# A mixture-of-experts layer: one sum row per token in DRAM in place of four rows per token

**Profile.** The page is one execution under the profiler, slowest core; times in us unless marked ns, Lnnn a source line. Parts: engine busy times, 40 slices in busy tenths (PEclk is TensorE's granted clock), DMA queues, the critical chain, the costliest instruction groups (busy, mean ns, idle before and its releaser), DMA issues.

```text
span 1675.9 us, 28012 instructions
## 1 busy us (share of the span) xinstructions
PE 1579.8 (94%) x10337; PEld 1275.9 (76%) x10338; DVE 1346.2 (80%) x1188; ACT 1069.5 (64%) x1011; POOL 313.4 (19%) x223
## 2 busy tenths in 40 slices
PE   5989899896989999999999999999999999999994
PEld 5666667674878788888888888888888888888883
DVE  5545546364579999999999999999999999999984
ACT  5534252434357777777777777777777777777772
POOL 6200000000000122212222222222121223121222
PEclk9999999998979999999999999999999999999997
DMA  6701011002469999999999999999999999999899
GB/s 191 252 28 38 27 39 40 27 2 88 168 239 387 358 365 366 369 369 363 354 374 357 375 377 365 353 367 364 365 364 361 352 364 364 362 370 371 343 329 207
DMA packets 100717, 467.26 MB, mean 279 GB/s; under 512 B 12695, under 2 KB 39351, under 8 KB 51376
## 3 DMA queue, kind: packets, MB, share of 16 engines
q1 hardware_dynamic: 86032, 429.65, 67.5%
q0 software_dynamic: 14624, 36.74, 7.1%
HBM read 454.84 MB, written 28.31 MB: 288 GB/s over the span
## 4 chain that ended last, share of the span: by engine, by line
PE 70%; DMA 3%; DVE 1%; issue 1%; ACT 0%; PEld 0%; POOL 0%; DVEq 0%; ACTq 0%; POOLq 0%; PEldq 0%
PE psum L1887 28%; PE psum L1890 14%; PE psum L1915 13%; PE psum L1920 6%; PE psum L1293 3%; DMA x<-expert_rows 2%; PE psum L1877 2%; PE psum L1867 2%; PE psum L1903 1%; PE psum L1857 1%; PE psum L1309 0%; DVE w_pieces_lo L1696 0%; DMA xg<-h_rows,gath_i 0%; ACT w_pieces_hi L1561 0%; PE psum L1301 0%
## 5 line engine op out<-in xcount | busy, mean ns | idle before, releaser
L1696 DVE TENSOR_TENSOR w_pieces_lo<-w_pieces,w_pieces_hi 128x2048 fp32r<-128x2048 f32 x384 | 870.9, 2288 | 78.5 <-ACT w_pieces_hi L1561 77.4
L1561 ACT ACTIVATE w_pieces_hi<-w_pieces 128x2048 fp32r<-128x2048 f32 x384 | 736.5, 1919 | 279.4 <-PE psum L1890 204.0
L1887 PE MATMUL psum<-w_pieces_hi,xh 128*128 128x512 f32 x1024 | 292.3, 407 | 0.5 <-DVE xl L1707 0.5
L1887 PE MATMUL psum<-w_pieces_hi,xl 128*128 128x512 f32 x1024 | 276.0, 391 | 0.0
L1890 PE MATMUL psum<-w_pieces_lo,xh 128*128 128x512 f32 x1024 | 275.7, 391 | 0.0
L1887 PEld LDWEIGHTS psum<-w_pieces_hi,xl 128*128 128x128 f32 x1024 | 192.8, 188 | 43.0
L1890 PEld LDWEIGHTS psum<-w_pieces_lo,xh 128*128 128x128 f32 x1024 | 192.3, 188 | 42.7
L1887 PEld LDWEIGHTS psum<-w_pieces_hi,xh 128*128 128x128 f32 x1024 | 181.6, 190 | 41.9 <-issue 11.8
L1515 POOL DMA_INDIRECT expert_rows<-ys,this_i x30 | 152.2, 5072 | 246.6 <-issue 246.6
L1915 PE MATMUL psum<-w_pieces_hi,ah 128*128 128x512 f32 x512 | 160.8, 395 | 0.0
L1915 PE MATMUL psum<-w_pieces_hi,al 128*128 128x512 f32 x512 | 158.2, 390 | 0.0
(11 more groups left out here) (363 smaller groups left out, 1945.4 us busy)
## 6 DMA issues: line engine op xcount, KB each, us to landing
w_pieces<-in_mlp_w SPq DMA_DIRECT2D x384, 1024.0 KB, 7.0
w_raw<-in_w_in SPq DMA_DIRECT2D x26, 512.0 KB, 3.9
expert_rows<-o_t POOLq DMA_DIRECT2D x4, 2048.0 KB, 14.2
x<-expert_rows POOLq DMA_DIRECT2D x16, 512.0 KB, 9.4
w_pieces<-in_w_out SPq DMA_DIRECT2D x8, 512.0 KB, 9.2
chunk_work<-in_x SPq DMA_DIRECT2D x4, 512.0 KB, 5.7
x<-in_x SPq DMA_DIRECT2D x4, 512.0 KB, 13.8
h_rows<-w_pieces POOLq DMA_DIRECT2D x4, 512.0 KB, 3.0
```

The costliest lines, as they stand in the source:

```text
L1561: nc.scalar.activation(hi[:, p % RING], raw[:, raw_slot(b, p)].rearrange("p r n -> p (r n)"), ACT.Copy).then_inc(s_hi, 1)
L1696: nc.vector.tensor_tensor(lo[:, p % RING], raw[:, raw_slot(b, p)].rearrange("p r n -> p (r n)"), hi[:, p % RING].bitcast(F32), ALU.subtrac ...
L1887: nc.tensor.matmul(bank(up_bank(b) + c), a[:, k, :], hi[:, p % RING, c * 512:(c + 1) * 512], start=False, stop=False)
```

**Timings so far.**

| | us |
|---|---|
| median of 3 runs | 1679.34 (1678.71 to 1679.82) |
| the profiled execution, its span | 1675.9 |
| TensorE matmul busy | 1579.8 (94%) |
| VectorE busy | 1346.2 (80%) |
| ScalarE busy | 1069.5 (64%) |
| GpSimd busy | 313.4 (19%) |
| chain that ended last: TensorE | 70% of the span |
| chain that ended last: DMA `x<-expert_rows` | 2% of the span |
| moved by DMA | 467.26 MB |

**Computes.**

```python
def moe_ffn(h, ...):
    logits = (xf @ router_w + router_b)
    top_val, top_idx = lax.top_k(logits, TOP_K)          # TOP_K = 4, N_EXPERTS = 32
    gates = jax.nn.softmax(top_val, axis=-1)
    ...
    def block(args):                                     # one expert's rows
        gu = xb @ mlp1_w[e] + mlp1_b[e]                  # 1024 -> 2048
        gate, up = gu[..., ::2], gu[..., 1::2]
        gate = jnp.minimum(gate, 7.0); up = jnp.clip(up, -7.0, 7.0)
        return ((up + 1.0) * gate * jax.nn.sigmoid(1.702 * gate)) @ mlp2_w[e] + mlp2_b[e]
    y = y * row_gate[:, None]
    out = jnp.zeros((T + 1, D)).at[row_tok].add(y)[:T]

def reference(...):
    ...
    x = x + concatenate([o_da, o_rw]) @ w_out            # called x2 below
    h = rmsnorm(x, ffn_norm_w)
    x = x + moe_ffn(h, ...)
    return rmsnorm(x, final_norm_w)
```

**Change tried.**

`expert_rows` is replaced by `sum_rows` with one row for each token. The routing stage stores x2 there. In the loop GpSimd gathers the current sums of an expert's tokens into `old`, which is the first tile of `x`, adds them to `ys`, and scatters the sum to the same rows. After the loop four plain loads bring `sum_rows` (2 MB) back into `x`. The zero filling in the front goes (a memset and four stores of 2 MB), and so do the three VectorE operations of the routing stage that numbered a token's four rows.

```diff
-        y_dram = nc.dram_tensor("expert_rows", (4 * S, D), F32, kind="Internal").ap()
+        sum_dram = nc.dram_tensor("sum_rows", (S, D), F32, kind="Internal").ap()
...
-        nc.gpsimd.memset(blank, 0.0).then_inc(s_blank, 1)
-        pool.wait_ge(s_blank, 1)
-        for n in range(4):
-            nc.gpsimd.dma_start(g["y_dram"][n * S:(n + 1) * S, :].rearrange("(a p) n -> p a n", p=P),
-                                blank.rearrange("p (a n) -> p a n", a=1).to_broadcast([P, S // P, D])).then_inc(s_blanked, 16)
-        pool.wait_ge(s_blanked, 64)
...
             if t == NT - 1:
                 pool.wait_ge(s_acc, NT)
                 g["zero_rows"]()
+            pool.wait_ge(s_x2, t + 1)
+            nc.gpsimd.dma_start(g["sum_dram"][t * P:(t + 1) * P, :], x[:, t, :]).then_inc(g["s_kept"], 16)
             pool.wait_ge(s_h2, t + 1)
             nc.gpsimd.dma_start(g["h2_dram"][t * P:(t + 1) * P, :], h2[:, t, :]).then_inc(s_store, 16)
...
-        chain(nc.vector.tensor_scalar(r1[:, 12:16], con("token"), 4.0, -BIG - 1.0, ALU.mult, ALU.add))
...
-        chain(nc.vector.tensor_tensor_scan(which[:].rearrange("p t e -> p (t e)"), con("firsts"), mask.rearrange("p t e -> p (t e)"),
-                                           0.0, ALU.mult, ALU.add))
-        nc.vector.tensor_tensor(info[:, :, 0:EXPERTS, 1], which[:], r1[:, 12:16].rearrange("p (t a) -> p t a", a=1).to_broadcast([P, NT, EXPERTS]),
-                                ALU.add)
...
+    old = x[:, 0, :]
...
+        def gather_old(r, e):
+            pool.wait_ge(s_this, r * SCATTERED + (e + 1))
+            pool.sem_inc(s_part, 1)
+            nc.gpsimd.indirect_dma_start(old, None, sum_dram, bass.IndirectOffsetOnAxis(this_i[:, 0:1], 0),
+                                         bounds_check=S - 1, oob_is_err=False).then_inc(s_old, 16)
+
         def scatter(r, e):
-            pool.wait_ge(s_this, r * SCATTERED + (e + 1))
             pool.wait_ge(s_y, r * EXPERTS + (e + 2))
+            pool.wait_ge(s_old, (r * SCATTERED + e) * 16 + 16)
             pool.sem_inc(s_part, 1)
-            nc.gpsimd.indirect_dma_start(g["y_dram"], bass.IndirectOffsetOnAxis(this_i[:, 0:1], 0), ys[:], None,
-                                         bounds_check=4 * S - 1, oob_is_err=False).then_inc(s_scat, 16)
+            nc.gpsimd.tensor_tensor(ys[:], ys[:], old, ALU.add).then_inc(s_new, 1)
+            pool.wait_ge(s_new, r * SCATTERED + (e + 1))
+            pool.sem_inc(s_part, 1)
+            nc.gpsimd.indirect_dma_start(sum_dram, bass.IndirectOffsetOnAxis(this_i[:, 0:1], 0), ys[:], None,
+                                         bounds_check=S - 1, oob_is_err=False).then_inc(s_scat, 16)
             pool.wait_ge(s_scat, (r * SCATTERED + e) * 16 + 16)
             pool.sem_inc(s_stored, 1)
...
             with pool.Fori(2, EXPERTS) as b:
                 prepare(r, b - 2)
+                gather_old(r, b - 2)
                 gather(r, b + 1)
                 scatter(r, b - 2)
...
-            for k in range(4):
-                for t in LAST_ROWS:
-                    if k:
-                        pool.wait_ge(s_row[t], (r * 4 + k) * 16)
-                        pool.sem_inc(s_part, 1)
-                    nc.gpsimd.dma_start(x[:, t, :], rows_v[t, :, k, :], accum_op=ALU.add).then_inc(s_row[t], 16)
+            for t in LAST_ROWS:
+                nc.gpsimd.dma_start(x[:, t, :], sum_v[t]).then_inc(s_row[t], 16)
...
             for n, t in enumerate(LAST_ROWS):
                 dve.wait_ge(s_hot, r * NT + (n + 1))
-                dve.wait_ge(s_row[t], r * 64 + 64)
+                dve.wait_ge(s_row[t], r * 16 + 16)
                 nc.vector.tensor_tensor(x[:, t, :], psum[...], x[:, t, :], ALU.add).then_inc(s_add, 1)
```

More of the change, by code:

```diff
@@ L82, in constant_tables @@
         "center": (p == c) - same / CH,
-        "firsts": np.broadcast_to(np.arange(NT * EXPERTS)[None, :] % EXPERTS != 0, (P, NT * EXPERTS)),
         "reset": np.broadcast_to(t % CH != 0, (P, S)),
@@ L160, in build_program @@
         with ExitStack() as st:
-            front(nc, d, sb, sem, st, dict(cst=cst, cols=cols, stat=stat, o_t=o_t, y_dram=y_dram), con, ident, psum, bank)
+            front(nc, d, sb, sem, st, dict(cst=cst, cols=cols, stat=stat, o_t=o_t), con, ident, psum, bank)
         x = sb(top, "x", [P, NT, D])
@@ L168, in build_program @@
             s_raw, s_gath = [sem(f"piece_loaded{p}") for p in range(RAW)], sem("rows_gathered")
-            g = dict(x=x, stat=stat, o_t=o_t, rank=rank, info=info, flags=flags, h2_dram=h2_dram, y_dram=y_dram,
+            g = dict(x=x, stat=stat, o_t=o_t, rank=rank, info=info, flags=flags, h2_dram=h2_dram, sum_dram=sum_dram, s_kept=sem("x2_kept"),
                      raw=raw, bias=bias, down_b=down_b, turned=turned, s_raw=s_raw, s_gath=s_gath, s_gates_copied=sem("gates_turned_copied"))
@@ L224, in front @@
     s_rest, s_part_out = sem("less_and_masks_ready"), sem("own_parts_copied")
-    s_blank, s_blanked = sem("blank_rows_ready"), sem("expert_rows_blanked")
     PE = Steps(sem("mix_tensor_steps"), MIX_PE)
@@ L284, in front @@
     ang, turns, taken = qr, kro, sc[:, 0, :]
-    blank = o_t[:, 2:4, :].rearrange("p k s -> p (k s)")
     w_v = d["w_in"][0].rearrange("(k p) n -> p k n", p=P)
@@ L749, in _ @@
             dve.wait_ge(PE.sem, PE.reached(j, "o_turn"))
-            if j == 2:
-                dve.wait_ge(s_blanked, 64)
             nc.vector.tensor_scalar(o_t[:, j, :], bank(6), cols[:, first + HEADS * NPAR:first + 1 + HEADS * NPAR], 1.0 - LAM_INIT,
@@ L1090, in output_and_route @@
     hidden = carve(P, NT, EXPERTS)
-    which = carve(P, NT, EXPERTS)
     eg = carve(P, NT, EXPERTS)
@@ L1381, in experts @@
     rank, info, flags, raw, bias, s_raw = (g[k] for k in ("rank", "info", "flags", "raw", "bias", "s_raw"))
-    x, stat, o_t, y_dram, down_b, turned = (g[k] for k in ("x", "stat", "o_t", "y_dram", "down_b", "turned"))
+    x, stat, o_t, sum_dram, down_b, turned = (g[k] for k in ("x", "stat", "o_t", "sum_dram", "down_b", "turned"))
     hi = sb(st, "w_pieces_hi", [P, RING, 2 * D], F32R)
@@ L1410, in experts @@
     s_blank = sem("gates_blanked")
-    s_row = [sem(f"rows_added{t}") for t in range(NT)]
+    s_row = [sem(f"sums_loaded{t}") for t in range(NT)]
     s_fw, s_add, s_ss, s_sd, s_rs, s_o, s_out = (sem(n) for n in ("final_w_loaded", "sums_ready", "x3_squared", "x3_deviation", "x3_rstd",
                                                                   "out_ready", "out_stored"))
-    s_sel31, s_wiped = sem("last_selected"), sem("expert_rows_wiped")
+    s_sel31, s_wiped = sem("last_selected"), sem("sums_kept_again")
+    s_old, s_new = sem("old_rows_gathered"), sem("rows_summed")
     sel_t = [xh[:, 4 * n:4 * n + 4, :].rearrange("p a b -> p (a b)") for n in range(2)]
@@ L1419, in experts @@
     gate_last = [tab[:, e, 2:3] for e in (EXPERTS - 2, EXPERTS - 1)]
-    rows_v = y_dram.rearrange("(t p k) n -> t p k n", p=P, k=4)
+    sum_v = sum_dram.rearrange("(t p) n -> t p n", p=P)
     last_banks = {0: 6, 3: 2, 1: 0, 2: 4}
@@ L1491, in _ @@
         pool.wait_ge(s_z, 1)
+        pool.wait_ge(g["s_kept"], 16 * NT)
         pool.sem_inc(s_stored, 1)
@@ L1507, in prepare @@
             pool.sem_inc(s_part, 1)
-            nc.gpsimd.tensor_copy(this_i[:], tab[:, bass.ds(e, 1), 1:2].rearrange("p a c -> p (a c)"))
+            nc.gpsimd.tensor_copy(this_i[:], tab[:, bass.ds(e, 1), 0:1].rearrange("p a c -> p (a c)"))
             nc.gpsimd.tensor_copy(this_g[:], tab[:, bass.ds(e, 1), 2:3].rearrange("p a c -> p (a c)")).then_inc(s_this, 1)
+        def gather_old(r, e):
[3 more added lines that the diff above has]
+                                         bounds_check=S - 1, oob_is_err=False).then_inc(s_old, 16)
         def scatter(r, e):
-            pool.wait_ge(s_this, r * SCATTERED + (e + 1))
             pool.wait_ge(s_y, r * EXPERTS + (e + 2))
+            pool.wait_ge(s_old, (r * SCATTERED + e) * 16 + 16)
             pool.sem_inc(s_part, 1)
-            nc.gpsimd.indirect_dma_start(g["y_dram"], bass.IndirectOffsetOnAxis(this_i[:, 0:1], 0), ys[:], None,
-                                         bounds_check=4 * S - 1, oob_is_err=False).then_inc(s_scat, 16)
+            nc.gpsimd.tensor_tensor(ys[:], ys[:], old, ALU.add).then_inc(s_new, 1)
[3 more added lines that the diff above has]
+                                         bounds_check=S - 1, oob_is_err=False).then_inc(s_scat, 16)
             pool.wait_ge(s_scat, (r * SCATTERED + e) * 16 + 16)
@@ L1543, in again @@
             pool.sem_inc(s_part, 1)
-            for n in range(4):
-                nc.gpsimd.dma_start(y_dram[n * S:(n + 1) * S, :].rearrange("(a p) n -> p a n", p=P),
-                                    xg[:].rearrange("p (a n) -> p a n", a=1).to_broadcast([P, S // P, D])).then_inc(s_wiped, 16)
+            for t in range(NT):
+                nc.gpsimd.dma_start(sum_v[t], x[:, t, :]).then_inc(s_wiped, 16)
             pool.wait_ge(s_wiped, r * 64)
```

**After the run.** New time over old: 1.0065, so slower.

The changed kernel takes 1690.60 us (median of 5 runs, 1686.26 to 1692.47), the kernel before 1679.82 us (5 runs, 1678.71 to 1680.41). The ratio is 1.0065 with a 95% interval from 1.0054 to 1.0076: it is slower by 0.65%. The profiled execution has a span of 1690.4 us, 14.5 us more than the 1675.9 us of before.

A forecast was written before the change was run, and what follows sets the result against it. TensorE was taken to set the loop's pace, while the end waited for accumulating loads. Savings of 10.2, 0.3 and 0.4 us, with nothing for front or loop, summed to about 10.9 us: 1668.4 us, range 1664.0 to 1673.0.

The forecast's parts named there:

- The end: Final additions after the loop: four plain loads replace sixteen dependent accumulating ones; 10.2 us less, then 0.3 us more saved.
- The first term: At the end: VectorE's first final addition starts near 1649.1 us, when its matmuls are done, 10.2 us less.
- the second: At the end: the remaining final additions no longer follow one another by landings, 0.3 us less.
- The routing stage: Ahead of the loop: three VectorE operations removed, estimated at 0.4 us less.
- The blank rows of the front: Front: 8 MB of blank rows go; no wait ended on a transfer between 50 and 90 us, so nothing gained.
- The gather of old rows: Expert loop: the added gather hides in GpSimd's idle 8.31 and 10.54 us around each expert's indices.
- The strongest way to slower: Expert loop: 30 gathers, 7.9 MB at 367 GB/s, add 21 us of waiting for weights, ending at 1689.4 us; slower overall 0.06.
- GpSimd's addition: Expert loop: takes about 3.4 us per expert, and the scatter's later landing hides in GpSimd's idle time.
- margin of some 2.5 us per expert: Expert loop: VectorE, whose subtraction beside GpSimd work took 1.46 us, keeps most of this spare time.

The follow-up runs named there:

- 90 memsets: Kernel before with three GpSimd memsets of ys ahead of each scatter in place of an addition: 1679.60 us, ratio 1.0001.

**Why the prediction was wrong.**

It said 1668.4 us, faster by 10.9 us; the kernel took 1690.6 us, 10.8 us slower. The main cause is an interference at SBUF: GpSimd's new addition of 128x1024 and VectorE's subtraction of the weights, both with two inputs in SBUF, don't run at the same time. Once per expert a subtraction takes up to 4.51 us instead of 2.29, TensorE then waits for VectorE at the transposes of the expert's activations, and an expert takes 36.81 us instead of 36.08, which makes 21 to 22 us over 30 experts. Put alone into the kernel before, this addition made it 21.0 us slower (1700.72 against 1679.69 us); taken out of the changed kernel, with all else kept, it left 1667.57 us.

- **The end, forecast at 10.2 us less up to the first final addition and 0.3 us less behind it: right.** The sixteen dependent accumulating loads had held up VectorE's first final addition for 13.70 us. With four plain loads it waits for TensorE alone, and the stretch from the load of the final norm's weights to the end went from 56.7 to 45.6 us. The first term was 10.2 us as said (40.2 to 29.9 us from the weights' load to the first addition); the second was 0.9 us and not 0.3.
- **The routing stage, three VectorE operations fewer, forecast at 0.4 us less: not contradicted, but not shown.** From the first load of the output projection's weights to the first gather it took 71.65 us before and 71.35 after. In the six profiled kernels it took 70.8 to 71.7 us with the three operations and 70.5 to 71.4 without them, a spread of 0.9 us in either group.
- **The blank rows of the front, forecast at nothing: no gain, as far as the runs tell.** The output projection's weights are first loaded at 407.6, 407.8 and 409.8 us in the three profiled kernels that write them, and at 410.1, 410.1 and 411.3 us in the three that don't. Equal fronts differ by up to 2.2 us, so no gain shows. All three without the blank rows are later, and in the profiled pair, the earliest and the latest of the six, this is the 3.6 us that the changed kernel lost ahead of the loop; whether there is a small loss stays open.
- **The gather of old rows, forecast as hidden: right.** With the gather and without the addition an expert took 36.05 us, and TensorE was busy for all of 1040 us. The strongest way to slower that was named, that the transfers have no time to spare and the gathers add 21 us, which ends at 1689.4 us, gives the measured number almost exactly and is wrong: the rate went up to 371 GB/s and nothing waited. A right number is no evidence for its mechanism.
- **GpSimd's addition, forecast as free: the step that failed.** The forecast checked that GpSimd had time for it, 8.31 and 10.54 us idle around each expert's indices, and it had; it put the addition at 3.4 us, and 24 of 30 took 2.72 to 2.80 us and six 7.12, 3.61 us in the mean. It then let VectorE keep most of its margin of some 2.5 us per expert, on the strength of one subtraction in the front that took 1.46 us beside GpSimd's work, and counted nothing for the loop. That pair of rows was already a case of the interference, on both sides. Two more rows of the kernel before show it:

```profile
43.78 1.29 POOL L354 TENSOR_TENSOR kro<-sc,kro 128x512 f32<-128x512 f32 x1
...
46.04 1.23 DVE L534 TENSOR_TENSOR w_lo_sb<-w_raw,w_hi_sb 128x1024 fp32r<-128x1024 f32 x1 [6.65 <-ACT w_hi_sb L373]
```

  With VectorE idle, GpSimd's addition of 128x512 took 1.29 us. The next one began at 46.74, while this subtraction ran until 47.27, and took 1.69 us. It ended at 48.43; the next subtraction began at 48.06, with 0.37 us of it left, and took 1.46 us where the median of the ten up to 110 us is 1.226. A loss of 0.23 us fits waiting for a remainder, and the price of such a meeting is then set by how much of the other engine's instruction is left, not by a percentage. With an addition of 2.26 us of its own work it was up to 2.2 us.
- **Why 2.2 us cost only 0.73 us per expert.** Over the same 29 experts VectorE was busy 1032.57 us in place of 976.27, its idle time gave back 34.9 of these 56.3 us, and 21.4 us lengthened the loop. The mean margin of 2.5 us did not count, because the transposes that wait come soon behind the meeting. In the kernel before, VectorE had finished what they need 1.19 us ahead of time; with the whole addition it finished 1.95 us later than that, and 0.76 us is left over, against 0.73 us measured. Cut into four instructions the same addition delayed it by 1.36 us in most experts, since the last quarter ran beside an instruction with one input in PSUM, which it did not hold up. The kernel then took 1672.51 us, 4.1 us above the forecast.

The Trainium skill, page "SBUF — State Buffer", section "Who interferes with whom", says this in one sentence: "A DVE instruction with two SBUF inputs contends with a GpSimd instruction that reads SBUF, not with one that only writes it: its second input comes through the shared read interface." The runs agree as far as they go: the subtraction with two SBUF inputs went from 2288 to 2463 ns in the mean beside the additions; an instruction with one input in PSUM took its usual 0.68 us beside a quarter of the addition; and 90 memsets, which only write, left the subtraction at 2288 ns. No run gave VectorE another instruction at the place of the whole addition, and by which interface the second input comes no run here shows. The section "SBUF: two separate sides" of the same page says that whichever of the two starts first has the shared ports for the whole instruction and the other fully blocks, and "Who interferes with whom" that the order of issue decides who that is. The blocking agrees with 4.51 us for the whole addition against 2.84 us for the quarters. The order is less plain here: both additions shown in the timeline began 1.83 us into a subtraction, and one took 2.73 us and the other 7.12 us, after two more subtractions had gone ahead of it.

**What to carry to other kernels.**

Before an idle GpSimd gets element-wise work, list the VectorE instructions that will run at that time and count those with two inputs in SBUF: here each GpSimd addition held one of them up by up to 2.2 us, whatever the bandwidths and the idle shares said. Add up the holds that fall ahead of the next instruction that waits for VectorE, and compare the sum with the slack at that place: 1.95 us against 1.19 us here. If the work must be there, cutting it can lower that sum where some of the pieces fall beside other instructions; four quarters brought back 18 of the 23 us here. And a loop whose first engine is busy all the time has slack on the second one only as far as the next wait between them; a mean per turn hides that.

**What the runs showed of the hardware.**

- GpSimd's addition of 128x1024 f32 took 2.73 us in the median and 7.12 us at most (six of thirty); once VectorE's subtraction had ended it needed 2.26 us. In pieces of 256 columns one took from 0.73 to 5.46 us, and 0.60 us after the subtraction.
- The memset of 128x1024 took between 954 and 963 ns in 90 cases, with VectorE busy beside it.
- Even the smallest read is held up. GpSimd's CAST of one column of indices, with a median of 0.186 us in the loop of the kernel before, had one of 2.04 us in the changed kernel, where it mostly falls into a subtraction and ends with it:

```profile
1047.03 2.28 DVE L1688 TENSOR_TENSOR w_pieces_lo<-w_pieces,w_pieces_hi 128x2048 fp32r<-128x2048 f32 x1
1047.54 1.81 POOL L1495 CAST this_i<-index_table 128x1 int32 x1 [6.88 <-DMA sum_rows<-ys,this_i]
```

- The issue of the indirect scatter took 5.14 us in the median before, 5.06 us without the addition, 2.15 us behind the addition and 1.73 us behind the memsets. It lay on no path here, and what lengthens it was not tried.
